# Two expert layers: the last results kept on the chip or in a buffer apart, their rows added by one-hot products, and residual tiles loaded in the order of use

### Which function is being tuned?

```python
def hier_moe(h, wg, bg, we, be, w_gate, w_up, w_down):
    ...
    combine = (one_hot(g_idx)[:, :, None] * (g_weight * e_weight)[:, None, :])   # two experts a token
    out = zeros_like(h)
    for g in range(MOE_GROUPS):
        a = einsum('nd,edf->nef', h, w_gate[g])
        u = einsum('nd,edf->nef', h, w_up[g])
        hid = silu(a) * u * combine[:, g, :, None]
        out = out + einsum('nef,efd->nd', hid, w_down[g])
    return out

# layer 0 (768 tokens: 512 and 256 of context); then layer 1's odd mixer begins
x = x + mod_l[5] * f[:512];  ctx = ctx + mod_c[5] * f[512:]
# layer 1 (512 tokens): the end of the program
x = x + mod_l[5] * f_l;  return x
```

### What was edited?

`y_rows` and `await_y_buffer`: the last quad's result of both layers goes to a buffer of its own (`mo.kept[0]` in layer 0), without a wait for the store before it. In layer 1 the last two results (`KEPT = 2`) aren't stored; their places in `moe_out` are written with zeros in an earlier stage (`ZeroRows`), the gathers wait for ten stores and the last gate/up product, and the kept rows are added by products with one-hot matrices in the four pairs of PSUM banks, with a third add for each tile on VectorE. The gathered rows go to the weights' places. Residual tiles come back in three lots where there were two. Of layer 1's projection weights four blocks are loaded early where it was three, and the gate rows' place moves with them. Two small moves go along: a load in an earlier stage is issued by ScalarE where GpSimd did it, and the memset of zeros has a semaphore of its own.

```diff
+KEPT = 2
@@ class ZeroRows (new; beside the even attention)
+        pool.wait_ge(k.zeros_ready.sem, self.ready + 1)
+        for quad in self.quads:
+            for at in (0, 512):
+                pool.dma_start(quad[:, at:at + 512], k.zeros[:, 0:512]).then_inc(k.zero_rows_stored.sem, 16)
...
@@ ExpertLoads.fill
         sp.wait_ge(self.gu_full[0], self.gu_full[1] + self.m)
...
+        if self.stores < self.m:
+            sp.dma_start(k.mo.iota_again, k.C["iota"]).then_inc(k.iota_landed.sem, 16)
         sp.wait_ge(self.y_full[0], self.y_full[1] + self.m - 1)
+        if self.stores < self.m:
+            self.await_stored(sp)
         for dst, src in self.back:
             sp.dma_start(dst, src).then_inc(k.tiles_back.sem, 16)
-        self.await_stored(sp)
-        self.combine.rows_landed(sp, 0)
+        if self.stores == self.m:
+            self.await_stored(sp)
+            self.combine.rows_landed(sp, 0)
+        for dst, src in self.next_back:
+            sp.dma_start(dst, src).then_inc(k.next_tiles_back.sem, 16)
+        if self.stores < self.m:
+            self.combine.last_taken(sp)
         for dst, src in self.late_back:
             sp.dma_start(dst, src).then_inc(k.late_tiles_back.sem, 16)
     def await_stored(self, eng):
-        eng.wait_ge(self.y_stored[0], self.y_stored[1] + 16 * self.m)
+        eng.wait_ge(self.y_stored[0], self.y_stored[1] + 16 * self.stores)
@@ Experts
+        self.stores = m - KEPT if self.gated else m
     def await_y_buffer(self, eng, t):
-        if t:
+        if 0 < t < min(self.stores, self.m - 1):
             self.after(eng, self.y_stored, 16 * t)
+    def y_rows(self, t):
+        if t >= self.stores:
+            return self.k.mo.kept[t - self.stores]
+        return self.k.mo.kept[0] if t == self.m - 1 else self.k.mo.ysb
         def y_store(t):
+            if t >= self.stores:
+                return
...
+        if self.gated:
+            w.combine.mark_tokens(dve, m)
         y_out(m - 1)
@@ Combine
+    BANKS = (0, 1), (2, 3), (4, 7), (5, 6)
     def gpsimd(self, pool, ch):
         self.back.await_stored(pool)
+        full = self.experts.gu_full
+        pool.wait_ge(full[0], full[1] + self.back.m)
...
+    def kept_rows(self, pe, j, i):
+        mo = self.k.mo
+        for hf in range(2):
+            last = pe.matmul(self.sums(i, hf), mo.token_hot[:, j, i * P:(i + 1) * P], mo.kept[j][:, 512 * hf:512 * hf + 512],
+                             start=(j == 0), stop=(j == KEPT - 1))
+        return last
+    def tensor(self, pe):
+        k = self.k
+        pe.wait_ge(k.token_hot.sem, self.hot + 1)
+        early = len(self.tiles) - 1
+        for j in range(KEPT - 1):
+            self.kept_taken(pe, j)
+            for i in range(early):
+                self.kept_rows(pe, j, i)
+        self.last_taken(pe)
+        for i in range(len(self.tiles)):
+            for j in range(KEPT - 1 if i < early else 0, KEPT):
+                last = self.kept_rows(pe, j, i)
+            last.then_inc(k.kept_added.sem, 1)
+    def mark_tokens(self, dve, m):
+        dve.wait_ge(k.iota_landed.sem, self.iota + 16)
+        for j in range(KEPT):
+            q = m - KEPT + j
+            for i in range(len(self.tiles)):
+                dve.tensor_scalar(mo.token_hot[:, j, i * P:(i + 1) * P], mo.iota_again, float(P * i), k.row_pair[:, q:q + 1],
+                                  ALU.add, ALU.is_equal)
+        dve.drain().then_inc(k.token_hot.sem, 1)
     def vector(self, dve, ch):
...
-            dve.tensor_tensor(k.X[:, t, :], k.X[:, t, :], acc, ALU.add).then_inc(k.both_done.sem, 1)
+            ch.step(dve.tensor_tensor(x, x, acc, ALU.add))
+            ch.wait()
+            dve.wait_ge(k.kept_added.sem, self.added + i + 1)
+            a, b = self.BANKS[i]
+            if b == a + 1:
+                halves = x.rearrange("p (a n) -> p a n", a=2)
+                last = dve.tensor_tensor(halves, k.ps[:, a:b + 1, :], halves, ALU.add)
+            else:
+                for hf in range(2):
+                    half = x[:, 512 * hf:512 * hf + 512]
+                    last = dve.tensor_tensor(half, self.sums(i, hf), half, ALU.add)
+            last.then_inc(k.both_done.sem, 1)
@@ CombineProject
-        parts = {3: (OQ, 512, 0), 4: (OQ, 512, 4), 5: (OQ + 512, 512, 0), 0: (OQ + 512, 512, 4), 1: (OK_, 256, 0), 2: (OK_, 256, 4)}
+        parts = {3: (OQ, 512, 0), 4: (OQ, 512, 4), 5: (OQ + 512, 512, 0), 2: (OQ + 512, 512, 4), 0: (OK_, 256, 0), 1: (OK_, 256, 4)}
-            if r >= 3:
+            if r >= 2:
                 early.append(loads[c0, k0])
@@ two_blocks
-        k.expertgate = k.ring[:, 1:3, 1024:SLOT]
+        k.expertgate = k.ring[:, 0:2, 1024:SLOT]
-            first, late = ([(0, 3), (4, 6)], [(3, 4)]) if l == 0 else ([(0, 2)], [(2, 4)])
+            first, then, late = ([(0, 1)], [(1, 3)], [(3, 4), (4, 6)]) if l == 0 else ([(0, 1)], [(1, 2), (3, 4)], [(2, 3)])
...
```

More of the change, by code:

```diff
@@ L959, in __init__ @@
         self.squares, self.roots, self.rows = k.row_squares.reserve(ST), k.row_roots.reserve(ST), k.row_normed.reserve(ST)
-        self.stored, self.stored_last = k.small_landed.reserve(16 * (ST + len(late))), k.last_row_stored.reserve(16)
+        self.stored, self.stored_last = k.small_landed.reserve(16 * ST), k.last_row_stored.reserve(16 * (1 + len(late)))
         def ready(eng, i):
@@ L982, in scalar @@
                 act.dma_start(self.away[:, i, :], k.X[:, i, :]).then_inc(k.last_row_stored.sem, 16)
+                for dst, src in self.late:
+                    act.dma_start(dst, src).then_inc(k.last_row_stored.sem, 16)
             for p in self.behind.get(i, ()):
@@ L1017, in gpsimd @@
             pool.wait_ge(k.row_normed.sem, self.rows + i + 1)
-            if i == ST - 1:
-                for dst, src in self.late:
-                    pool.dma_start(dst, src).then_inc(k.small_landed.sem, 16)
             if i < ST - 1:
@@ L1024, in rows_stored @@
     def rows_stored(self, eng):
-        eng.wait_ge(self.k.small_landed.sem, self.stored + 16 * (ST + len(self.late)))
-        eng.wait_ge(self.k.last_row_stored.sem, self.stored_last + 16)
+        eng.wait_ge(self.k.small_landed.sem, self.stored + 16 * ST)
+        eng.wait_ge(self.k.last_row_stored.sem, self.stored_last + 16 * (1 + len(self.late)))
 class Transposes(Stage):
@@ L1298, in vector @@
         if self.packs[0]["units"][0]["bias"] is None:
-            ch.step(dve.memset(k.zeros, 0.0))
-            ch.wait()
+            dve.memset(k.zeros, 0.0).then_inc(k.zeros_ready.sem, 1)
+            dve.wait_ge(k.zeros_ready.sem, 1)
         for i in range(N + 4):
@@ L2554, in vector, with __init__, gpsimd @@
         dve.wait_ge(self.k.gate_rows.sem, self.base + 16 * len(self.pairs))
+class ZeroRows(Stage):
+    def __init__(self, k, quads):
+        super().__init__(k)
+        self.quads = quads
+        self.ready, self.stored = k.zeros_ready.reserve(1), k.zero_rows_stored.reserve(32 * len(quads))
+    def gpsimd(self, pool, ch):
+        k = self.k
[3 more added lines that the diff above has]
+                pool.dma_start(quad[:, at:at + 512], k.zeros[:, 0:512]).then_inc(k.zero_rows_stored.sem, 16)
+        pool.wait_ge(k.zero_rows_stored.sem, self.stored + 32 * len(self.quads))
 class RowStores(Stage):
@@ L2871, with __init__ @@
 class ExpertLoads:
-    def __init__(self, k, l, A, router, dispatch, gu_full, y_full, y_stored, back, late_back, gates):
+    def __init__(self, k, l, stores, A, router, dispatch, gu_full, y_full, y_stored, back, next_back, late_back, gates):
+        self.stores = stores
         self.k, self.w, self.m, self.gu_full, self.y_full, self.y_stored = k, A["experts"][l], dispatch.m, gu_full, y_full, y_stored
@@ L2880, in __init__ @@
         self.down_landed = [t.reserve(16 * len(range(a, NEXP, DOWNS))) for a, t in enumerate(k.down_landed)]
-        self.back, self.late_back, self.gates = back, late_back, gates
+        self.back, self.next_back, self.late_back, self.gates = back, next_back, late_back, gates
+        self.next_tiles_back = k.next_tiles_back.reserve(16 * len(next_back))
         self.tiles_back, self.late_tiles_back = k.tiles_back.reserve(16 * len(back)), k.late_tiles_back.reserve(16 * len(late_back))
@@ L2957, in await_tiles, with await_next_tiles @@
         eng.wait_ge(self.k.tiles_back.sem, self.tiles_back + 16 * len(self.back))
+    def await_next_tiles(self, eng):
+        eng.wait_ge(self.k.next_tiles_back.sem, self.next_tiles_back + 16 * len(self.next_back))
     def await_late_tiles(self, eng):
@@ L2972, with __init__ @@
 class Experts(Stage):
-    def __init__(self, k, l, A, router, dispatch, rows, y, back, late_back, gates):
+    def __init__(self, k, l, A, router, dispatch, rows, y, back, next_back, late_back, gates):
         super().__init__(k)
@@ L2996, in __init__ @@
         self.second_landed = (k.second_landed.sem, k.second_landed.reserve(16))
-        self.y_stored = (k.y_stored.sem, k.y_stored.reserve(16 * m))
```

(64 more changed lines are left out.)

### What does the profiler show before the change?

The page is one execution under the profiler, slowest core; times in us unless marked ns, Lnnn a source line. Parts: engine busy times, 40 slices in busy tenths (PEclk is TensorE's granted clock), DMA queues, the critical chain, the costliest instruction groups (busy, mean ns, idle before and its releaser), DMA issues.

```text
span 2013.8 us, 29382 instructions
## 1 busy us (share of the span) xinstructions
PE 1889.5 (94%) x11094; PEld 1071.4 (53%) x11094; DVE 1218.6 (61%) x1954; ACT 641.1 (32%) x1274; POOL 263.0 (13%) x319
## 2 busy tenths in 40 slices
PE   7999999999999999999998999899997999998993
PEld 4867875544444444555646764633334678655331
DVE  3213777587787563368845634677756757446774
ACT  2002662100000101232313631256653556323551
POOL 3000110011111000012200012611102000051101
PEclk9999999999999999999999999999998989999997
DMA  8632100766766442411111011689965020139995
GB/s 264 166 84 95 43 12 27 248 237 241 254 245 233 147 157 94 133 42 43 42 42 63 2 38 71 267 316 365 358 254 212 1 85 2 35 137 371 386 416 206
DMA packets 108475, 323.91 MB, mean 161 GB/s; under 512 B 9064, under 2 KB 43016, under 8 KB 89905
## 3 DMA queue, kind: packets, MB, share of 16 engines
q1 hardware_dynamic: 77920, 190.56, 26.4%
q0 software_dynamic: 25024, 112.01, 15.6%
q10 hardware_dynamic: 5392, 19.47, 2.4%
HBM read 291.48 MB, written 35.76 MB: 163 GB/s over the span
## 4 chain that ended last, share of the span: by engine, by line
PE 79%; DVE 6%; issue 5%; DMA 5%; PEldq 1%; PEld 1%; ACT 1%; POOL 1%; POOLq 0%; DVEq 0%; ACTq 0%; SPq 0%
PE ps L3598 15%; PE ps L3029 7%; PE ps L2217 6%; PE ps L466 6%; PE ps L1190 5%; PE ps L1236 4%; PE ps L1211 4%; PE ps L3399 4%; PE ps L1837 4%; PE ps L364 3%; PE ps L3050 3%; DMA X<-moe_rows,row_token 2%; PE ps L335 2%; PE ps L1915 2%; PE ps L2193 2%
## 5 line engine op out<-in xcount | busy, mean ns | idle before, releaser
L3598 PE MATMUL ps<-wide 128*128 128x512 f32 (+1 forms) x736 | 306.5, 575 | 1.9 <-issue 1.7
L3598 PEld LDWEIGHTS ps<-wide 128*128 128x128 f32 x736 | 138.3, 190 | 166.2 <-issue 164.1
L3029 PE MATMUL ps<-wide,X 128*32 x448 | 200.1, 600 | 2.1 <-DVE X L3200 2.1
L3029 PE MATMUL ps<-Z,X 128*32 128x512 f32 x1344 | 200.5, 600 | 0.0
L2217 PE MATMUL ps<-wide 128*128 128x512 f32 (+1 forms) x384 | 148.3, 542 | 0.5 <-issue 0.5
L1544 DVE SCALAR_TENSOR_TENSOR Z<-Z,wide 128x2048 f32<-128x2048 f32 x56 | 131.6, 2350 | 2.8
L1190 PE MATMUL ps<-T 64*128 64x256 f32 (+1 forms) x888 | 111.8, 382 | 9.2 <-DVE nm L1329 5.9
L3029 PEld LDWEIGHTS ps<-wide,X 128*32 128x32 f32 x448 | 47.4, 111 | 126.5 <-issue 126.5
L1261 ACT ACTIVATE T<-T,nm 128x768 f32<-128x768 f32 (+3 forms) x112 | 86.7, 775 | 78.5 <-DVE nm L1329 78.5
L2217 PEld LDWEIGHTS ps<-wide 128*128 128x128 f32 x384 | 71.6, 190 | 68.7 <-issue 65.3
L3633 ACT ACTIVATE Z<-ps 128x512 f32<-128x512 f32 x22 | 13.1, 597 | 289.8 <-PE ps L3598 289.7
(11 more groups left out here) (440 smaller groups left out, 3467.3 us busy)
## 6 DMA issues: line engine op xcount, KB each, us to landing
wide<-in_experts SPq DMA_DIRECT2D x64, 1024.0 KB, 9.0
Z<-in_mod_w POOLq DMA_DIRECT2D x32, 1024.0 KB, 5.3
T<-in_experts SPq DMA_DIRECT2D x32, 1024.0 KB, 12.0
X<-in_mod_w POOLq DMA_DIRECT2D x16, 1024.0 KB, 5.2
moe_out<-X ACTq DMA_DIRECT2D x28, 512.0 KB, 8.3
wide<-in_w_down SPq DMA_DIRECT2D x12, 1024.0 KB, 6.7
wide<-in_w_gate SPq DMA_DIRECT2D x22, 512.0 KB, 5.9
wide<-in_w_up SPq DMA_DIRECT2D x22, 512.0 KB, 6.8
```

Of the source, the lines that this page charges most:

```text
L3029: last = pe.matmul(ps[rows, t % 2, :], mo.xT[:, c, rows], w_rows, start=(c == 0), stop=(c == DK - 1))
L3598: last = pe.matmul(self.gu.bank(u)[:, columns], w, self.rhs(c)[:, columns], start=(c == 0), stop=(c == DK - 1))
```

### What were the times without the change?

| | |
|---|---|
| time, median of 3 runs | 2016.99 us (2013.76 to 2017.64) |
| the profiled execution | 2015.57 us, span 2013.8 us |
| granted TensorE clock, mean | 0.977 |
| busy share of the span | PE 94%, DVE 61%, ACT 32%, POOL 13% |
| the chain that ended last | PE 79%, DVE 6%, issue 5%, DMA 5% |
| HBM read, written | 291.48 MB, 35.76 MB |

### What happened to the run time?

Run time went down by 0.7%.

The changed kernel took 2004.31 us (median of six runs, 1998.19 to 2006.07) beside 2017.32 us of the kernel before (six runs): a ratio of 0.993 with a 95% interval of 0.9912 to 0.9947, that is 11 to 18 us less, 13.0 by the medians. The forecast was 2004.0.

What follows compares the result with a forecast made beforehand. At the second layer's end VectorE's adds were taken to bind, with gathers some 3 us ahead; 4 us from the first layer and about 9 from the second make 13 off 2017.0, so 2004.0 us, range 1999.5 to 2009.5.

Steps and rivals of the forecast that it cites:

- 4 in the first expert layer: First expert layer's end, last stores to first projection: about 4 us less, by a separate buffer for the last result.
- 9 in the second: Second expert layer's end, which ends the program: adds done at about 2002 instead of about 2010.6, about 9 us gained.
- a buffer apart takes that wait away: the last store, the gather and the first projection come about 4 us earlier: First layer's end: the last result's copy, at 1508.56 behind a store, could start when its product is full, about 1504.
- freed stores: First layer's end: later residual tiles free the stores, but the fourth early weight block loads 1 MB in front; 4 us counted.
- The extra early weight block: First layer's stores: held up 2.5 us beyond the wait's return, plus half-clock products later, gives 2020.5 us; slower 0.03.
- the gathers would start 13 us earlier: Second layer's end: gathers need only the third-last store and last gate/up product; last rows land about 1995, not 2008.1.
- VectorE's three adds a tile would bind: Second layer's end: three adds of 1.23 us per tile instead of two set the pace, gathers some 3 us ahead.
- its sum is ready at about 1989: Second layer's end: the first tile's sum is ready at about 1989, after its one-hot products, before VectorE's remaining adds.
- begin the one-hot products 8.4 us after the silu: Second layer's end: TensorE starts six one-hot products from 1982.2, while the last result is pending; ScalarE's silu at 1973.84.
- forecast 6.9: Second layer's end: one-hot products at 0.86 us each, six from 1982.2 and two more for the first tile.
- the forecast of 31: Second layer's end, from its last silu to the end of the span: about 31 us.

### Why was the prediction right in the sum and wrong in its parts?

The forecast of 2004.0 us met the measured 2004.31 (from 2017.32), but it had the 13 us as 4 in the first expert layer and 9 in the second. By the stretches of the traces they are about 4.3 in the first, 5.6 in the second and 3.3 in a place that the forecast left out; 13.2 together. So the hit is luck in part: some 3.4 us too many in the second layer stood against 3.3 that weren't counted. Nor does the 13.2 prove the split: by the medians the change gave 11 to 18 us, and the two traces differ by 2.4 and 2.8 us, in favour of the changed kernel, at two more places where TensorE was granted less clock before, and where kernels with equal code vary as well.

**The first layer's 4 us: the size was right, the cause wrong.** The step "a buffer apart takes that wait away: the last store, the gather and the first projection come about 4 us earlier" failed. With the buffer apart and the old lots of residual tiles, the stretch from the third-last result's copy to the first projection product took 41.9 us, as before (41.3); with the new lots and the shared buffer 38.0, with both 36.9 to 37.8. What gave the 4 us is that one residual tile (512 KB) and no longer five load beside the last two stores: with five, the second-last store took 7.9 to 9.6 us, and with the buffer apart, where the last no longer waits for it, the last too (8.4); with one tile they took 5.5 to 6.4 us and 2.6 to 4.5. Taking a wait away in front of a transfer moved the same transfer into the same crowd. That the prediction counted freed stores as a mere side effect was the error. The extra early weight block cost nothing visible: with the old lots the stretch took 41.9 us with it, 41.3 and 42.0 without.

**The second layer: 5.6 us where 9 was forecast.** That the gathers would start 13 us earlier was right (0.7 us after the last silu, 14 before), that VectorE's three adds a tile would bind from the first sum on as well (3.65 us from tile to tile), and holding the gathers back made the end 38.2 us, so their early start matters. The mis-sized term was "its sum is ready at about 1989", 15.2 us after the last silu: VectorE's add of it started 17.4 to 20.4 us after the silu in four executions, and the end took 32.9, 33.6, 35.7 and 35.8 us, beside 40.0 and 40.2 without this part. The forecast let TensorE begin the one-hot products 8.4 us after the silu; they began after 10.2 to 11.5 us, and after 9.1 with the gathers and residual loads held. They stand behind TensorE's drain after the last down product, which took 3.8 to 5.2 us beside the early gathers and 2.8 with them held. DMA traffic alone doesn't do that: in the kernel before, this drain took 2.8 us too, beside 372 GB/s of stores and loads without gathers (367 GB/s with them in the changed kernel). So it is likely the gathers, whose early start the gain comes from, that cost part of it; no run held them alone. In the two executions with the longer end TensorE had been idle for 2.6 us before the one-hot products, and the granted clock of the next 4 us was 0.60 and 0.57: the first products ran partly at the 1.2 GHz level, and the eight that the first tile needs took 8.7 and 8.8 us. In the two with the shorter end it had been idle for 1.3 and 2.0 us, the clock stayed at 1.00, and the eight took 7.1 us (forecast 6.9). With six of the sixteen products left out the sum came 15.8 us after the silu and the end took 31.3 us, which the forecast of 31 had expected of all sixteen.

The Trainium skill, "SBUF — State Buffer", section "SBUF: two separate sides", says that the engines' and the DMA's sides of the memory can't contend, so that a DMA can't slow an engine's work. The kernel before agrees: with 372 GB/s beside its last product, TensorE's drain was as short as with the traffic held, 2.82 us. That the drain is longer beside the gathers, 3.8 to 5.2 us, doesn't refute it: where the delay arises isn't told by these runs.

**The 3.3 us that were left out.** The diff's small move of the rope table's load from GpSimd to ScalarE was not in the sum at all. That load was the last thing in GpSimd's queue before a meeting of all engines, and the meeting waited for the drain of that queue, 7.2 to 7.4 us, which ended 0.3 to 0.4 us after the load had landed (6.8 to 7.0 us from issue to landing). With the load on ScalarE the meeting was over 2.3 us before the load landed. From the norm's last add to the next projection's second lot of products it took 26.35 to 26.52 us in the three kernels with the load on GpSimd, and 23.1 in all with it on ScalarE; put back alone in that stage, with the rest of the stage unchanged, it took 26.5. Part of it is the wait (1.8 us), the rest products that ran slower after it (1.66 and 7.99 us in place of 1.07 and 7.10 for the first two lots of sixteen records; the granted clock of the 14 us there was 0.88 before and 1.00 after).

The Trainium skill, "DMA: Bandwidth & Descriptors", section "SWDGE vs HWDGE vs iDMA", says that software on GpSimd computes the descriptors of its DMAs, and dedicated hardware those of ScalarE's and SyncE's. The traces agree in sign: a drain of 7.20 us right behind GpSimd's load, and one of 0.95 us on ScalarE's queue, 3.2 us after it issued the same load. Whether the computing of descriptors has a part in that isn't shown; the drain's end follows the load's landing.

**The main cause of the measured outcome** is thus three waits shortened at the ends of stages: about 5.6 us by gathers that start before the last results are done, 4.3 by keeping residual loads out of the last stores' way, 3.3 by a load taken out of GpSimd's queue ahead of a meeting. The first layer's part with the moved load alone took 2007.85 us beside 2016.44 (ratio 0.996), the second layer's part alone 2010.87 (0.9973); the two ratios multiply to 0.9933, that of the whole (0.993). With the old order of the residual tiles and the load back on GpSimd, all else as changed, it took 2009.33 beside 2017.43, 8.1 us less (3.2 to 10.5), where 5.6 would be left by this account.

The zeros that are written for the kept rows, and the residual lots of the second layer, weren't tried by themselves.

### What carries over to other kernels?

When a store stands on the chain, look at what else loads beside it before adding a buffer in front of it: here the buffer alone gave nothing and the order of the loads gave 4 us. Read a diff's small moves with the same care as the large one: the last DMA of GpSimd's queue ahead of a barrier was worth 3.3 us. And an early start of gathers isn't free for the chain beside it: TensorE's drain beside them took 3.8 to 5.2 us in place of 2.8. Price the work that it overlaps, not only the transfer.

### What did the runs show of the hardware?

Executions of one kernel differ by several microseconds, in part by waits that are just met or just missed. In the trace of the changed kernel a weight block landed so late that TensorE waited 1.67 us for it, until 132.67 us, and the granted clock of the next 8 us was 0.57, near the lower of its two levels, 1.2 GHz. TensorE's timeline, and then the busy times, clock and DMA share of two stretches:

```profile
132.67 6.63 PE L1705 MATMUL ps<-Z,wide 64*128 64x31 f32 x64 [1.67 <-DMA wide<-in_cmp_v_w]
```

```profile
124.00:132.00 8.00, 7.00 (x16) 2.83 (x16) 2.24 (x4) 0.00 (x0) 0.00 (x0) 1.00 0.97 189
132.00:140.00 8.00, 7.33 (x65) 7.02 (x66) 0.00 (x0) 0.00 (x0) 0.00 (x0) 0.57 1.11 301
```

The same 64 products took 3.77 us in the trace before, and the whole trace is 5.9 us behind that of before from there on (the last products of the input projection, L1837, begin at 174.31 in place of 168.41), by nothing that the diff touches.
